# Rearranging a depthwise convolution's chunks: SBUF to SBUF in eight transfers, or through DRAM in two

## What was changed

Two DRAM tensors are added, `us` and `vs`, one chunk-sized slot for each of the eight chunks. `up_load` copies the whole chunk as it lies in `UV` to `us` in one transfer, waits on SyncE for its end, and reads it back rearranged into `UP` in one transfer. `v_store` waits for the eighth group's eviction, writes the whole of `UP` rearranged to `vs` in one transfer, waits for its end, and reads it back into `UV` in one transfer, now with the four halo blocks of each phase as well. The semaphore counts that others wait for go from eight transfers to one.

```diff
+    us_d = nc.dram_tensor("us", [NCH, 128, PH * NB], BF16, kind="Internal").ap()
+    vs_d = nc.dram_tensor("vs", [NCH, 128, PH * NB], BF16, kind="Internal").ap()
...
                     if c >= 3:
-                        e.wait_ge(d_v[c % 3], 16 * NG * (c // 3))
-                    for g in range(NG):
-                        e.dma_start(out=UP[c % 3][:, g, :],
-                                    in_=UV[16 * g:16 * (g + 1), c].rearrange("p s b -> p (s b)")).then_inc(d_up[c % 3], 16)
+                        e.wait_ge(d_v[c % 3], 16 * (c // 3))
+                    e.dma_start(out=us_d[c], in_=UV[:, c].rearrange("p s b -> p (s b)")).then_inc(d_us, 16)
+                    e.wait_ge(d_us, 16 * (c + 1))
+                    e.dma_start(out=UP[c % 3], in_=us_d[c].rearrange("(g k) (s b) -> (k s) g b", g=NG, s=PH)).then_inc(d_up[c % 3], 16)
 
                 def v_store(c):
-                    for g in range(NG):
-                        e.wait_ge(act_v.sem, act_v.at["conv", c, g])
-                        if g == 0:
-                            e.wait_ge(d_up[c % 3], 16 * NG * (c // 3 + 1))
-                        e.dma_start(out=UV[16 * g:16 * (g + 1), c, :, 4:NB], in_=UP[c % 3][:, g, 4:NB]).then_inc(d_v[c % 3], 16)
+                    e.wait_ge(act_v.sem, act_v.at["conv", c, NG - 1])
+                    e.wait_ge(d_up[c % 3], 16 * (c // 3 + 1))
+                    e.dma_start(out=vs_d[c].rearrange("(g k) (s b) -> (k s) g b", g=NG, s=PH), in_=UP[c % 3]).then_inc(d_vs, 16)
+                    e.wait_ge(d_vs, 16 * (c + 1))
+                    e.dma_start(out=UV[:, c].rearrange("p s b -> p (s b)"), in_=vs_d[c]).then_inc(d_v[c % 3], 16)
...
                     if h == 1:
-                        e.wait_ge(d_v[(NCH - 1) % 3], 16 * NG * ((NCH - 1) // 3 + 1))
+                        e.wait_ge(d_v[(NCH - 1) % 3], 16 * ((NCH - 1) // 3 + 1))
...
                     if g == 0:
-                        e.wait_ge(d_up[c % 3], 16 * NG * (c // 3 + 1))
+                        e.wait_ge(d_up[c % 3], 16 * (c // 3 + 1))
                         e.wait_ge(dve_cm.sem, dve_cm.at["cm", c, 3])
...
```

More of the change, by code:

```diff
@@ L382, in build_nc @@
         d_pw = sem("d_pw")
+        d_us = sem("d_us")
+        d_vs = sem("d_vs")
         d_up = [sem("d_up%d" % i) for i in range(3)]
@@ L542, in weights @@
                         for c in range(NCH - 3, NCH):
-                            e.wait_ge(d_v[c % 3], 16 * NG * (c // 3 + 1))
+                            e.wait_ge(d_v[c % 3], 16 * (c // 3 + 1))
                         e.wait_ge(pe_out.sem, pe_out.at["conv", NCH - 1, NG - 1])
```

## What the kernel has to compute

```python
def conformer_conv(h, w1, b1, w_dw, b_dw, ln_g, ln_b, w2, b2):
    u = h @ w1 + b1
    a, g = jnp.split(u, 2, axis=-1)
    u = a * jax.nn.sigmoid(g)
    u = lax.conv_general_dilated(                 # causal, depthwise, width 31
        u, w_dw[:, None, :].astype(u.dtype),
        window_strides=(1,), padding=[(CONV_WIDTH - 1, 0)],
        dimension_numbers=("NWC", "WIO", "NWC"),
        feature_group_count=D_MODEL) + b_dw
    u = jax.nn.silu(layer_norm(u, ln_g, ln_b))
    return u @ w2 + b2

...
    mod = c_act @ ada_w[i] + ada_b[i]             # shifts, scales, gates from c
    x = x + (1.0 + g_m)[:, None, :] * y           # y: the token mixer's result
    h = modulate(rms_norm(x, norm_ffn_g[i]), sh_f, sc_f)
    x = x + (1.0 + g_f)[:, None, :] * swiglu_ffn(h, ...)
```

## Baseline

| what | value |
|---|---|
| time, median of 3 runs | 1578.12 us (1576.49 to 1579.12) |
| the profiled execution's own time | 1590.95 us |
| its span on the slowest core | 1589.4 us (cores 1559.1 to 1589.4) |
| PE busy | 1351.8 us, 85% of the span |
| DVE, ACT busy | 783.6 us (49%), 540.1 us (34%) |
| chain that ended last | PE 66%, DVE 10%, DMA 9%, issue 8%, ACT 6% |
| queue of SyncE (hardware_dynamic) | 36256 packets, 25.64 MB, 6.2% of 16 engines |
| queue of GpSimd (software_dynamic) | 17104 packets, 67.69 MB, 24.9% of 16 engines |

### Profiler output for the unedited kernel

The page is one execution under the profiler, slowest core; times in us unless marked ns, Lnnn a source line. Parts: engine busy times, 40 slices in busy tenths (PEclk is TensorE's granted clock), DMA queues, the critical chain, the costliest instruction groups (busy, mean ns, idle before and its releaser), DMA issues.

```text
span 1589.4 us, 23338 instructions; the slowest of 8 cores (1559.1 to 1589.4 us)
## 1 busy us (share of the span) xinstructions
PE 1351.8 (85%) x8104; PEld 727.8 (46%) x8104; DVE 783.6 (49%) x1248; ACT 540.1 (34%) x940; POOL 39.9 (3%) x73
## 2 busy tenths in 40 slices
PE   1588899446779999999999987788999999999884
PEld 0233465223335555555554444445555555554441
DVE  0244455237675543444444455667544444444476
ACT  1465247436754311111111166776311111111242
POOL 0000000000000000000000000000000000000000
PEclk9867789768889999999999998889999999999997
DMA  8920767656001362643404100000830303000033
GB/s 151 222 49 3 131 106 135 115 99 106 1 1 18 64 107 54 99 94 60 81 1 80 25 1 1 1 1 1 159 80 1 60 1 60 1 1 1 1 84 129
DMA packets 53472, 94.83 MB, mean 60 GB/s; under 512 B 11632, under 2 KB 45552, under 8 KB 46448
## 3 DMA queue, kind: packets, MB, share of 16 engines
q0 software_dynamic: 17104, 67.69, 24.9%
q1 hardware_dynamic: 36256, 25.64, 6.2%
HBM read 144.11 MB, written 8.39 MB: 96 GB/s over the span
## 4 chain that ended last, share of the span: by engine, by line
PE 66%; DVE 10%; DMA 9%; issue 8%; ACT 6%; SPq 1%; DVEq 0%; ACTq 0%; POOL 0%; POOLq 0%
PE ps L720 18%; PE ps L731 18%; PE ps L746 15%; DMA sb<-adaw 4%; DVE sb L1073 4%; PE ps L680 3%; PE ps L677 3%; DMA sb<-x 2%; PE ps L692 2%; PE ps L661 2%; DVE sb L1021 2%; PE ps L706 2%; ACT sb L882 1%; DMA sb<-w 1%; ACT sb L838 1%
## 5 line engine op out<-in xcount | busy, mean ns | idle before, releaser
L746 PE MATMUL ps<-sb 128*128 128x416 bf16 (+2 forms) x1760 | 354.7, 339 | 38.3 <-DVE sb L1073 38.1
L1073 DVE SCALAR_TENSOR_TENSOR sb<-ps,sb 128x416 f32<-128x416 f32 (+2 forms) x560 | 351.7, 640 | 50.2 <-PE ps L746 17.9
L720 PE MATMUL ps<-sb 128*128 128x416 bf16 (+2 forms) x1760 | 362.5, 348 | 0.0
L731 PE MATMUL ps<-sb 128*128 128x416 bf16 (+2 forms) x1760 | 350.7, 340 | 0.0
L912 ACT ACTIVATE sb<-ps 128x416 f32<-128x416 f32 (+2 forms) x220 | 112.5, 511 | 680.7 <-PE ps L720 680.3
L1067 DVE TENSOR_TENSOR sb<-ps,sb 128x416 bf16<-128x416 f32 (+2 forms) x220 | 128.7, 585 | 428.3 <-PE ps L731 422.3
L746 PEld LDWEIGHTS ps<-sb 128*128 128x128 bf16 x1760 | 166.5, 97 | 186.1 <-issue 63.3
L720 PEld LDWEIGHTS ps<-sb 128*128 128x128 bf16 x1760 | 171.5, 98 | 147.2 <-issue 14.7
L731 PEld LDWEIGHTS ps<-sb 128*128 128x128 bf16 x1760 | 168.4, 96 | 143.8 <-issue 1.7
L838 ACT ACTIVATE sb<-sb 128x416 bf16<-128x416 f32 (+5 forms) x240 | 119.9, 535 | 71.9 <-DVE sb L1073 49.9
L882 ACT ACTIVATE sb<-sb 128x416 bf16<-128x416 f32 (+3 forms) x160 | 113.1, 730 | 74.2 <-DVE sb L1021 74.1
(11 more groups left out here) (60 smaller groups left out, 696.2 us busy)
## 6 DMA issues: line engine op xcount, KB each, us to landing
sb<-adaw POOLq DMA_DIRECT2D x24, 1024.0 KB, 10.2
sb<-wg POOLq DMA_DIRECT2D x8, 1024.0 KB, 10.1
sb<-wu POOLq DMA_DIRECT2D x8, 1024.0 KB, 16.3
sb<-wd POOLq DMA_DIRECT2D x8, 1024.0 KB, 21.8
sb<-x SPq DMA_DIRECT2D x4, 1664.0 KB, 13.1
y<-sb SPq DMA_DIRECT2D x4, 1664.0 KB, 6.6
sb<-w POOLq DMA_DIRECT2D x6, 1024.0 KB, 11.5
sb<-sb SPq DMA_DIRECT2D x64, 65.5 KB, 3.5
```

The lines of the kernel that those rows point to most:

```text
L720: m = e.matmul(cols(pair_banks(s)[0], n), ring[slot_of(L, p)][0][:, kc, fi * 128:(fi + 1) * 128], uv(k, j, kc), start=kc == 0, stop=kc == ...
L731: m = e.matmul(cols(pair_banks(s)[1], n), ring[slot_of(L, p)][1][:, kc, fi * 128:(fi + 1) * 128], uv(k, j, kc), start=kc == 0, stop=kc == ...
L746: m = e.matmul(out_bank(s)[:, :n], ring[slot_of(L, p)][2][:, fi, do * 128:(do + 1) * 128], z[:, fi, :n], start=fi == 0, stop=fi == nf - 1)
L1073: e.scalar_tensor_tensor(xv(k, j, c), cols(out_bank(s), n), gate, xv(k, j, c), ALU.mult, ALU.add).then_inc(dve_x.sem, 1)
```

## On the chip

Slower: a run takes 2.5% more time than it did.

The changed kernel takes 1616.54 us (median, 1615.89 to 1617.95), the kernel before 1577.90 us in the same comparison: a ratio of 1.0249, 95% interval 1.0235 to 1.0262, or about 39 us more. In some of the later comparisons the medians of the kernel before hold disturbed runs; the ratios leave them out, and they are what is read.

What follows compares the result with a forecast made beforehand. TensorE was taken to set the pace almost everywhere, stopping for rearrangement transfers around the change. Last load +2.6, last store +6.7 and earlier chunks +3 made 1578.1 + 12.3, about 1590.5 us, range 1582 to 1603.

Steps and rivals of the forecast that it cites:

- the step that failed: Earlier chunks' loads, ahead of the last chunk: mostly covered by slack, with +3 us added for SyncE's standing still and later loads.
- one delayed load: An earlier chunk's load that, before the change, took 11.95 us to land beside weight loads while TensorE waited for it.
- The estimate of 4 to 4.5 us per leg: Each half-megabyte transfer through DRAM: 4 to 4.5 us to land, so 9.7 us for a pair with its two issues.
- The last store: End of the convolution stage: the pair ends about 9.7 us behind the last eviction instead of 3, exposed, +6.7 us.
- The last load: Last chunk's load at the end of the convolution stage: 9.7 us for the pair against 7.1 before, exposed, +2.6 us.
- The other side: Rival: sixteen short issues were the slow part, whole-chunk legs land in 2.5 to 3 us; about 1574 us, chance faster 0.07.

## Review

### Why slower was right and 12 us was a third of it

**The main cause.** The kernel lost 39 us (1577.90 to 1616.54) mainly because SyncE, whose one queue issues loads and stores in a fixed order, now waits for its own transfers inside the loop that feeds the convolution. Of the two transfers, or legs, that now make a load or a store, it waited for the first to land, 139 us in all. When the added writes to DRAM alone were put into the kernel before, and SyncE waited 1.7 us for them, it grew by 0.33% (0.00 to 0.65), about 5 us, and by 10 us on the median of its eight cores, which is called the median core below. When waits alone were put in, 45 transfers of 1 KB that held SyncE for 84 us at next to no traffic, it grew by 3.5%, about 55 us. The length of one leg sets much of the loss: with only the store's write to DRAM made in whole 4192-byte rows in place of 524-byte runs, everything else kept, some 18 of the 39 us went.

**The middle: the step that failed.** The prediction gave the earlier chunks slack and added 3 us for them; in the middle of the stage, from TensorE's first `pw1` of chunk 4 to its stop for the load of chunk 7, they lost 21.8 us on the slowest core and 27.6 on the median one. It counted one delayed load, and never summed what SyncE itself has to do for each chunk. Before, TensorE began a new chunk's convolution every 15.6 us on average (179.41 to 288.90 us for the seven steps from chunk 0 to chunk 7). SyncE's round from one store to the next took 11.55 us at its shortest before, nearly all of it issues of eight stores and eight loads:

```profile
197.40 6.11 SPq L482 DMA_DIRECT2D sb<-sb  x8
203.70 5.09 SPq L474 DMA_DIRECT2D sb<-sb  x8
208.95 7.83 SPq L482 DMA_DIRECT2D sb<-sb  x8
```

(SyncE's timeline before: start, us.) After, the same round took 19.85 us:

```profile
197.81 0.47 SPq L484 DMA_DIRECT2D vs<-sb  x1
207.93 0.33 SPq L486 DMA_DIRECT2D sb<-vs  x1
208.46 0.33 SPq L477 DMA_DIRECT2D us<-sb  x1
217.14 0.37 SPq L479 DMA_DIRECT2D sb<-us  x1
217.66 1.25 SPq L484 DMA_DIRECT2D vs<-sb  x1
```

The issues shrank to 1.5 us, and some 18 us went to waiting, for a store's leg of 10.1 us and a load's of 8.6. A round below TensorE's pace became one above it, so the loads fell behind: chunk 4, whose last `pw1` TensorE had finished at 192.7 us, was sent off only at 227.41, behind the store of chunk 2. By then it had no lead left, and its second leg, issued at 234.76, ran beside two weight transfers of 1024 KB that GpSimd had just issued:

```profile
234.56 0.53 POOL L523 DMA_DIRECT2D sb<-adaw  x1 [25.50 <-PE ps L649]
235.08 0.54 POOL L535 DMA_DIRECT2D sb<-w  x1
```

(GpSimd's timeline after.) The leg took 16.63 us, against 5.7 at the median, and TensorE stopped 14.79 us. Before, the same pair was issued at 232.89 and 233.41 us; the load of chunk 5 beside it took the 11.95 us that the prediction had pointed to, and TensorE, which had the convolution of chunk 4 to do meanwhile, stopped only 2.80 us. The stop is thus backlog and collision together; how much each made by itself is not shown.

The same sum fits the directions, though no run tests it for them. With the load alone through DRAM the kernel lost 0.35%: its leg's wait, 6.2 us at the median, takes the place of eight issues that took 5 to 6 us. With the store alone it lost 1.33%: its eight issues had run under the convolution as the groups were evicted, and now a leg of 8.0 us at the median begins behind the last eviction, with the next load queued behind it. The two make 26.5 us, both together 39; a reading is that either one alone uses up slack that the other needs as well.

**The legs' length.** The estimate of 4 to 4.5 us per leg was taken from a small transfer (3.5 us) and a large one to DRAM that ran late in the kernel (6.6 us, in runs of 1664 bytes). The medians were 6.9 us for the load's write to DRAM, 5.7 for its read back, 9.5 for the store's write and 5.0 for its read back. The worst is the one that writes 524-byte runs into DRAM: 6.6 us at the last store on the slowest core (4.5 to 6.7 over the cores), and 2.7 us there with whole rows. The Trainium skill, page "DMA: Bandwidth & Descriptors", section "Specifications", gives 512 B as the smallest transfer for line rate; runs of 524 B are above that and still took 2.4 times as long as whole rows on the slowest cores here (2.0 times by the medians of the cores), so the measurement decides.

**The end.** For the last load and the last store together the prediction said 9.3 us; the slowest core lost about 16, the median one about 12. The last store was sized well: 6.7 us expected, 7.6 measured from the last chunk's first convolution to the `adaw` issue (6.6 on the median core), though its pair took 11.0 us where 9.7 were expected. The last load was not: 2.6 us expected, 8.7 measured (5.4). Its pair took 12.4 us (302.85 to 315.25) where 9.7 were expected and the eight had taken 7.1, which is 5.3 of the 8.7; the other 3.4 came because it was issued only when the wait for an earlier store let SyncE go (302.32), after TensorE had already run out of work.

**The other side.** The way to a faster kernel supposed that a whole-chunk leg lands in 2.5 to 3 us even beside the weights. Alone a leg in whole rows did (2.7 us); beside the weights none of the four was under 5 us at the median.

**What stays open.** Two other orders of SyncE's issues returned nothing in time. With all four legs kept and the loads run up to three chunks ahead the ratio was 1.0248, against 1.0249 without. With the store alone through DRAM and the next load issued between its legs it was 1.0150, against 1.0133. Each put a wait in another place; an order, or a second issuing queue, without such waits was not tried. And the two parts are not independent: what else the DMA engines carry lengthens a leg (the one of 16.63 us beside the weights), and the leg is what SyncE waits for. That the traffic by itself costs only 5 to 10 us is shown only for traffic that SyncE hardly waits for.

### What to carry to other kernels

Before replacing many transfers by few with a wait between them, add up what the issuing engine does per round, its waits for its own transfers included, and hold it against the pace of the engine that it feeds: eight issues of about 0.65 us were cheaper than one waited leg of 8 to 10 us, and part of them ran under the work that made the data. In a staging copy through DRAM look at the length of the runs that are written: here the write in long rows was the short one (2.7 us against 6.6), and a scatter on the read back, as the load has it, took 5.3 to 6.1 us at the median in the three kernels that kept SyncE's order and had it. When moving a wait returns nothing, look whether it has only changed its place, and test traffic and waits apart.

### What the runs showed of the hardware

At the last store the same 524 KB took 6.6 us into DRAM in 524-byte runs and 2.7 us in 4192-byte runs on the slowest cores (medians of the eight cores 5.7 and 2.8 us), and the share of the queue over the whole kernel fell with it from 8.2% of 1614.6 us to 7.0% of 1596.5 us, about 20 us of all sixteen engines for eight such legs. The same page of the Trainium skill, section "Anatomy of one DMA — SWDGE (gpsimd) path", says that a semaphore wait happens on the issuing sequencer and never in the DMA engines. The trace agrees for the sequencer: 45 transfers of 1 KB, each of which landed after 1.3 us at the median, held SyncE's queue for 83.6 us because each was waited for; what the DMA engines themselves do at a semaphore no run here shows.
